# Mixture-of-experts tokens moved through a DRAM table of slots by indirect DMA in place of one-hot matmuls, with four slots of raw expert weights

**Trace summary.** The page is one execution under the profiler, slowest core; times in us unless marked ns, Lnnn a source line. Parts: engine busy times, 40 slices in busy tenths (PEclk is TensorE's granted clock), DMA queues, the critical chain, the costliest instruction groups (busy, mean ns, idle before and its releaser), DMA issues.

```text
span 1775.5 us, 21668 instructions
## 1 busy us (share of the span) xinstructions
PE 1655.8 (93%) x8183; PEld 1350.7 (76%) x8183; DVE 1130.1 (64%) x1247; ACT 884.5 (50%) x1059; POOL 49.0 (3%) x63
## 2 busy tenths in 40 slices
PE   4989999899999998998989999999999999999995
PEld 4986476689999944786868788787878778787783
DVE  3665212644443335636469798897879879798883
ACT  3453112443332313425357666676667766667671
POOL 2010000000000002000000000000000000000000
PEclk9999959989999998589889999999999999999997
DMA  7423411134444414010559898989989899898970
GB/s 245 143 96 101 162 55 60 54 99 147 142 133 148 140 67 151 1 48 1 184 211 353 287 359 292 353 304 335 350 280 366 283 366 336 295 355 295 356 282 31
DMA packets 288770, 366.87 MB, mean 207 GB/s; under 512 B 6051, under 2 KB 243190, under 8 KB 288710
## 3 DMA queue, kind: packets, MB, share of 16 engines
q1 hardware_dynamic: 286278, 358.15, 57.4%
q0 software_dynamic: 2432, 7.92, 1.4%
HBM read 361.59 MB, written 4.46 MB: 206 GB/s over the span
## 4 chain that ended last, share of the span: by engine, by line
PE 51%; DVE 4%; ACT 3%; issue 2%; POOL 0%; ACTq 0%; DVEq 0%
PE bank L1104 25%; PE bank L1118 12%; PE bank L756 3%; ACT part L1531 2%; PE bank L1086 2%; DVE part L2131 2%; PE bank L1035 1%; PE bank L1130 1%; PE bank L733 1%; PE bank L1009 1%; PE bank L1150 1%; PE bank L774 0%; DVE xg L2136 0%; DVE view L1661 0%; ACT ysb L1566 0%
## 5 line engine op out<-in xcount | busy, mean ns | idle before, releaser
L2131 DVE TENSOR_TENSOR part<-view,part 128x2048 fp32r<-128x2048 f32 x264 | 604.1, 2291 | 126.7 <-ACT part L1531 126.1
L1531 ACT ACTIVATE part<-view 128x2048 fp32r<-128x2048 f32 x264 | 504.3, 1914 | 134.9 <-PE bank L1104 132.3
L1104 PE MATMUL bank<-part,xg 128*128 128x512 f32 x2112 | 516.2, 401 | 18.3 <-DVE xg L2136 16.8
L1104 PEld LDWEIGHTS bank<-part,xg 128*128 128x128 f32 x2112 | 401.7, 193 | 107.9 <-DVE xg L2136 18.5
L1118 PE MATMUL bank<-part,hidT 128*128 128x512 f32 x1056 | 257.5, 393 | 6.6 <-DVE part L2131 6.6
L1118 PEld LDWEIGHTS bank<-part,hidT 128*128 128x128 f32 x1056 | 199.2, 189 | 51.2 <-DVE part L2131 9.8
L963 PE MATMUL bank<-hT,ffn_w 128*128 128x320 f32 x1056 | 157.4, 311 | 3.2 <-DVE hT L1656 3.1
L963 PEld LDWEIGHTS bank<-hT,ffn_w 128*128 128x128 f32 x1056 | 156.1, 189 | 4.8 <-issue 3.3
L756 PE MATMUL bank<-h,e_tile 128*128 128x320 f32 x576 | 90.3, 319 | 12.8 <-DVE h L1656 6.7
L756 PEld LDWEIGHTS bank<-h,e_tile 128*128 128x128 f32 x576 | 87.7, 194 | 15.2 <-DVE e_tile L1647 7.1
L733 PE MATMUL bank<-view,view 128*128 128x128 f32 (+4 forms) x369 | 59.4, 325 | 28.9 <-DMA view<-in_xattn_q_norm 14.0
(11 more groups left out here) (266 smaller groups left out, 1650.7 us busy)
## 6 DMA issues: line engine op xcount, KB each, us to landing
view<-in_moe_w SPq DMA_DIRECT2D x264, 1024.0 KB, 7.4
view<-in_ffn_w SPq DMA_DIRECT2D x44, 512.0 KB, 4.6
view<-in_even_w_in SPq DMA_DIRECT2D x6, 2048.0 KB, 14.8
view<-in_ffn_w SPq DMA_DIRECT2D x8, 1408.0 KB, 6.0
view<-in_attn_w_in SPq DMA_DIRECT2D x3, 2048.0 KB, 7.7
view<-in_xattn_w_k SPq DMA_DIRECT2D x2, 2048.0 KB, 9.7
view<-in_xattn_w_v SPq DMA_DIRECT2D x2, 2048.0 KB, 8.7
view<-in_even_w_out SPq DMA_DIRECT2D x2, 2048.0 KB, 9.0
```

The lines of the kernel that those rows point to most:

```text
L1104: ins = mm(H, xg[x][:, 4 * q + k], split(part[q][w], 4)[:, k], start=q == 0 and k == 0 and n == 0, stop=q == 1 and k == 3 and n == 2)
L1531: A(part[q][0], raw, ACT.Copy).then_inc(sg(f"split_hi{q}"), 1)
L2131: V.tensor_tensor(part[q][1], raw, part[q][0].bitcast(F32), ALU.subtract).then_inc(sg(f"split_lo{q}"), 1)
```

**Timings so far.**

- median of 3 runs: 1778.94 us (1778.65 to 1780.15)
- span of the profiled execution: 1775.5 us
- device time of the profiled execution: the page gives none beside its span
- PE busy: 1655.8 us, 93%
- DVE busy: 1130.1 us, 64%
- ACT busy: 884.5 us, 50%
- POOL busy: 49.0 us, 3%
- moved by DMA: 366.87 MB, mean 207 GB/s
- from the first expert matmul to the end: 901.9 to 1775.5 us

**Reference program.**

```python
def moe_swiglu(h, router, w1, w3, w2):
    logits = (h @ router).astype(F32)
    top_v, top_i = lax.top_k(logits, TOP_K)
    gates = jax.nn.softmax(top_v, axis=-1)
    gate_full = jnp.sum(jax.nn.one_hot(top_i, N_EXPERTS, dtype=F32) * gates[..., None], axis=-2)
    out = jnp.zeros(h.shape, F32)
    for e in range(N_EXPERTS):
        out = out + gate_full[..., e:e + 1] * swiglu(h, w1[e], w3[e], w2[e]).astype(F32)
    return out
```

**Change tried.** Tokens go through a DRAM tensor `slots` of 25 x 128 rows of 1024, one row for each slot of each pass and a spare block. POOL clears it with zeros in the first layer, behind its rope tables. Once the slot numbers `row_at` are known, six indirect DMAs (three blocks of tokens, two experts each) write `hnat`, now unsplit, to the slots. Each pass reads its 128 rows by one plain DMA into `xsel` (`load_slots`, one pass ahead), TensorE transposes them at the end of stage 9 (`turn_selected(i + 1)`), and the output, without gate, goes back to the same rows from `ysb` by another DMA. At the end six indirect DMAs bring each token's two rows to `picked`, DVE multiplies them by the gates and adds them to `xnat`, and SP writes three blocks out. `select`, `scatter`, the one-hot and gate work and their copies are gone. The raw weights have four slots in place of three (`DEEP`), so that the loads of stages 0, 1 and 2 wait for stages 8, 9 and 10 of the pass before, and the others for the stage four back.

```diff
-    WE = [view(ring_at + s * 6144, 4096) for s in range(3)]
-    WD = [view(ring_at + s * 6144 + 4096, 2048) for s in range(3)]
+    DEEP = 4
+    WE = [view(ring_at + s * 6144, 4096) for s in range(DEEP)]
+    WD = [view(ring_at + s * 6144 + 4096, 2048) for s in range(DEEP)]
...
+    picked = view(ring_at, 6 * D).rearrange("p (b k n) -> p b k n", b=3, k=2)
+    slots = nc.dram_tensor("slots", [(PASSES + 1) * P, D], F32, kind="Internal").ap()
...
+        def slot_done(n, j):
+            if j >= DEEP:
+                return n - DEEP + 1
+            return n - j - 10 + (j + (10 - j) // DEEP * DEEP)
...
-                sp.wait_ge(sg("split_lo1"), n + (-1, -1, -2)[s] if j < 3 else n - 2)
+                sp.wait_ge(sg("split_lo1"), slot_done(n, j))
...
+        for b, (t0, n) in enumerate(BLOCKS):
+            sp.wait_ge(sg("y_final"), b + 1)
+            to = a["y_prompt"][0, t0:t0 + n] if t0 < TP else a["y_sample"][0]
+            sp.dma_start(to, xnat[0:n, b]).then_inc(sg("y_written"), 16)
+        sp.wait_ge(sg("y_written"), 48)
...
     @block.gpsimd
...
         pool.wait_ge(sg("rope_tables"), 12)
+        pool.memset(zeros, 0.0).then_inc(sg("zeros_set"), 1)
+        pool.wait_ge(sg("zeros_set"), 1)
+        for n in range(5):
+            rows = slots[n * 5 * P:(n + 1) * 5 * P]
+            pool.dma_start(rows.rearrange("(p r) (q n) -> p (r q) n", p=P, n=P),
+                           zeros.unsqueeze(1).broadcast_to([P, rows.shape[0] // 16, P])).then_inc(sg("slots_cleared"), 16)
+            pool.wait_ge(sg("slots_cleared"), 16 * n + 16)
...
+        pool.wait_ge(sg("rows_ready"), 1)
+        for b, (t0, n) in enumerate(BLOCKS):
+            for k in range(2):
+                read(pool, ("hnat", b, k))
+            for k in range(2):
+                pool.indirect_dma_start(slots, bass.IndirectOffsetOnAxis(row_at[0:n, k, b:b + 1].bitcast(I32), 0),
+                                        hnat[0:n, b], None).then_inc(sg("scattered"), 16)
+        pool.wait_ge(sg("scattered"), 96)
+        def load_slots(i):
+            pool.dma_start(xsel, slots[bass.ds(i * P, P), :]).then_inc(sg("sel_loaded"), 16)
+        def move_slots(i):
+            pool.wait_ge(sg("turned"), 2 * i + 2)
+            load_slots(i + 1)
+            for half in range(2):
+                pool.wait_ge(sg(f"ysb_ready{half}"), i + 2)
+            pool.dma_start(slots[bass.ds(i * P, P), :], ysb).then_inc(sg("y_stored"), 16)
+            pool.wait_ge(sg("y_stored"), 16 * i + 16)
+            pool.sem_inc(sg("ysb_free"), 1)
+        load_slots(0)
+        with pool.Fori(0, E) as i:
+            move_slots(i)
...
+        for b, (t0, n) in enumerate(BLOCKS):
+            for k in range(2):
+                pool.indirect_dma_start(picked[0:n, b, k], None, slots,
+                                        bass.IndirectOffsetOnAxis(row_at[0:n, k, b:b + 1].bitcast(I32), 0)) \
+                    .then_inc(sg(f"picked{b}"), 16)
...
     @block.tensor
...
-        def select(i):
-            pe.wait_ge(sg("onehot"), 3 * i + 3)
+        def turn_selected(i):
+            pe.wait_ge(sg("sel_loaded"), 16 * i + 16)
             pe.wait_ge(sg("xg_low"), 2 * i + 1)
             for half in range(2):
-                for b, (t0, n) in enumerate(BLOCKS):
-                    for r in range(2):
-                        ins = mm(GA[half], onehot[0:n, b], hnat[r][0:n, b, half * 512:(half + 1) * 512],
-                                 start=b == 0 and r == 0, stop=b == 2 and r == 1)
...
-                if j in (2, 3, 4) and not first:
-                    scatter(i - 1, 2 * j - 4)
-                    scatter(i - 1, 2 * j - 3)
...
                 if j == 9:
-                    select(i + 1)
+                    turn_selected(i + 1)
...
-        def output_high(i):
+        def output_0(i):
             act.wait_ge(sg("part_used2"), 11 * i + 12)
-            act.wait_ge(sg("scat_ready"), i + 1)
-            for half in range(2):
-                A(ysb[0][:, half * 512:(half + 1) * 512], Y[half], ACT.Copy, scale=gslot).then_inc(sg("ysb_high"), 1)
+            act.wait_ge(sg("ysb_free"), i + 1)
+            A(ysb[:, 0:512], Y[0], ACT.Copy).then_inc(sg("ysb_ready0"), 1)
...
+        def output_1(i):
+            dve.wait_ge(sg("part_used2"), 11 * i + 12)
+            dve.wait_ge(sg("ysb_free"), i + 1)
+            V.tensor_copy(ysb[:, 512:1024], Y[1]).then_inc(sg("ysb_ready1"), 1)
...
+        for b, (t0, n) in enumerate(BLOCKS):
+            dve.wait_ge(sg(f"picked{b}"), 32)
+            x = xnat[0:n, b]
+            link(V.scalar_tensor_tensor(x, picked[0:n, b, 0], gsel[0:n, 2, b:b + 1], x, ALU.mult, ALU.add))
+            V.scalar_tensor_tensor(x, picked[0:n, b, 1], gsel[0:n, 3, b:b + 1], x, ALU.mult, ALU.add) \
+                .then_inc(sg("y_final"), 1)
```

More of the change, by code:

```diff
@@ L267, in build @@
     idxf = split(take(24), 3)
[L268 to L269 removed]
+    eq = take(48).rearrange("p (k b e) -> p k b e", k=2, b=3)
     chosen = split(take(24), 3)
[L271 to L272 removed]
     rank = split(take(24), 3)
+    over = take(48).rearrange("p (k b e) -> p k b e", k=2, b=3)
+    row = take(6).rearrange("p (k b) -> p k b", k=2)
+    row_at = take(6).rearrange("p (k b) -> p k b", k=2)
+    gsel = take(12).rearrange("p (n b) -> p n b", b=3)
     load = take(8)
     maxload = take(1)
[L276 removed]
     assert top[0] <= ARENA, top[0]
     top[0] = x_region
[L279 removed]
+    ysb = take(D)
     act1 = take(256)
@@ L414, in build @@
     plan_norm(5)
-    for b in range(3):
-        plan(("logit", b), "misc")
+    plan("logit", "misc")
     for b in range(3):
@@ L1121, in moe_down @@
             ins.then_inc(sg("part_used2"), 1)
-        def scatter(i, q):
-            b, half = divmod(q, 2)
-            if q < 2:
-                pe.wait_ge(sg(f"ysb_ready{half}"), i + 2)
-            pe.wait_ge(sg("scattered"), 6 * i + q)
-            for r in range(2):
-                ins = mm(O[q % 2], scat[:, b], ysb[r][:, half * 512:(half + 1) * 512], start=r == 0, stop=r == 1)
-            ins.then_inc(sg("scatter_done"), 1)
         def moe_pass(i, first=False):
-            if not first:
-                turn_selected(i)
             for j in range(11):
@@ new lines, in _ @@
+        out = full(dve, "rank")
+        link(V.tensor_copy(rank, split(out[:, 0:3 * E], 3)))
+        for k in range(2):
+            ins = V.tensor_scalar(over[:, k], rank, float(P * (k + 1)), float((E - 1) * P), ALU.is_ge, ALU.mult)
+        link(ins)
+        base = const[:, C_BASE:C_BASE + E].unsqueeze(1).broadcast_to([P, 3, E])
+        V.tensor_tensor(rank, rank, base, ALU.add).then_inc(freed("rank"), 1)
+        link(V.tensor_tensor(over[:, 0], over[:, 0], over[:, 1], ALU.add))
+        read(dve, "rank")
@@ L2112, in _ @@
+        link(V.tensor_tensor(rank, rank, over[:, 0], ALU.add))
+        for k in range(2):
+            ins = V.tensor_tensor(over[:, k], rank, eq[:, k], ALU.mult)
+        link(ins)
+        link(V.reduce_sum(row, over, axis=AX.X))
+        V.tensor_copy(row_at.bitcast(I32), row).then_inc(sg("rows_ready"), 1)
         out = full(dve, "load")
```

232 lines of the change are left out of this document (74 added, 158 removed).

**Forecast.** PE, busy 93% of the span, was taken as the bound. Passes -48.5, first pass -3.7, ahead of the passes +9.0 and end +6.5 sum to -36.7 us: 1742 us on the median's scale, range 1726 to 1765.

**After the run.** The kernel now needs 2.8% less time.

The changed kernel takes 1729.62 us (1728.23 to 1731.78), the kernel before 1779.55 in the same runs: ratio 0.9724, 95% interval 0.971 to 0.9739. Forecast were 1742 and 1726 to 1765. The span went from 1775.5 to 1726.7, by 48.8 us.

A forecast was written before the change was run, and what follows sets the result against it.

The forecast's parts named there:

- The passes: Seven passes, stage 10 to stage 10: each falls from 106.05 to 99.1 us, 6.93 less; -48.5 in all.
- the 4.10 us of stages 2 to 6: Extra time there from scatter, gates and transposed one-hots; all of it goes, and the stages fall to 8.43 us.
- the eviction: Eviction of `ysb` ahead of a weight part on ACT: halves on each engine, winning 0.5 of its 0.6 us.
- the turn: Stage 10 to stage 0: keeps its 3.44 us extra; PE idle 3.4 in place of 2.4, moved transposes win nothing.
- The first pass: It has no scatter; loses 3.37 - 1.04 at stage 9 and 1.4 of table work at stage 5: -3.7 us.
- The weights: Loads within the passes: 360 GB/s needed, 403 seen in a window; fourth slot is cover, no ACT waits, priced 0.
- Rival (b): In the passes the weights become the bound, at 358 GB/s or less: 1745 to 1765 us; 10 in 100.
- Ahead of the passes: Logits to first expert matmul: ranking, six scatters and slot read delay it from 901.9 to 910.9, +9.0 us.
- Rival (a): Twelve indirect DMAs at both ends decide, slower than before; break-even 4.1 us each, 1802 us at 6 each; 6 in 100.
- The end: Last eviction to the end: store, flag, six gathers, sums and last store take 26.15 in place of 19.65, +6.5 us.
- The clearing: POOL zeroing 13.1 MB between rope tables and sine products: done by 405 us, hidden, priced at 0.

The follow-up runs named there:

- the split turn: Changed kernel with the gathered tokens split into parts half by half, as soon as stage 10 has read that half: 1711.5 us, ratio 0.9651.
- the other run: Changed kernel with six plain DMAs of the same rows in place of the six indirect ones ahead of the passes: 1725.07 and 1740.81 us.
- the two second profiles: Kernel before and changed kernel, each profiled again word for word: logits to end 901.1 and 862.5 us, 38.6 less; medians 1777.72 and 1730.17 us.

**Why the prediction was right.**

**The passes.** The direction, the place and the mechanism were those forecast: the 4.10 us of stages 2 to 6 went whole, `select` went and left 0.88 for the transposes (1.04 forecast), the eviction gave 0.52 (0.5), the turn kept its length because `xg` and not the transposes sets it. A pass won 7.92 in place of 6.93. Of the difference 0.5 is the clock: the prediction had every turn at the lower of its two levels, and two of seven were not. The plain stage is 8.40 or 8.41 and not 8.43, some 0.25 in eleven, and the turn is 0.19 shorter. That the moved transposes win nothing at the turn held, and the run with them moved back shows that the move even costs 0.88 a pass, or 1.33 with the clock of that profile.

The first pass won 5.9 (3.7 forecast). Stages 5 and 9 gave 4.1, as forecast within 0.4. Stages 2 and 3, where DVE had the gate steps priced at nothing or below 1, gave 0.9; stage 0 lost 0.7; and stage 1 gave 1.6, since its 24 matmuls were at the lower clock before and not after (5.48 us above). Before:

```profile
911.76 7.07 PE bank L1104 x24
```

**The weights.** The price of 0 was right, the argument was not. The window of 403 GB/s was a burst of 5 us; what the engines sustain with these 1 KB runs is 368, at a share of 1.08. The changed kernel already asks 362. The same forecast would have failed for a pass 3 us shorter, as the split turn shows. Rival (b) was nearer than its chance said, though its limit was of the short runs and not of the memory.

**Ahead of the passes** is the term that was mis-sized: +9.0 forecast, +14.9 measured. `row_at` came 17.7 us after the logits (18.5 forecast). The scatters took 16.5 to land (12.5), the slot read 7.8 (5.0), and the 1.94 and 1.46 behind it were exact. With the weights held back they took 12.3 and 3.9: what the forecast had too low was the weights that run beside them. The issue of an indirect DMA, taken as 1.0 between 0.5 and 3, was 0.90 to 1.05 for four of the six, and 1.87 and 1.88 for two, which were issued while DVE made two low parts (882.45 to 886.9); the first, issued 0.08 us ahead of these, took 1.05. The Trainium skill ("SBUF — State Buffer", section "Who interferes with whom") says that a DVE instruction with two inputs in SBUF contends with a POOL instruction that reads SBUF. The trace agrees for POOL, 1.88 beside them and 0.91 after, while DVE's two took 4.49 together, no longer than elsewhere; the six plain DMAs of the other run, issued over the same stretch, took 0.54 each. Rival (a) needed 4.1.

**The end** was +5.4 (+6.5 forecast), by errors both ways. Shorter were the store, which landed after 2.9 us (4.7), the reading of the flag behind it, 1.7 (3.5), and the last store and the stop, 3.4 (6.3). Longer were the six gathers with their gaps, 7.2 (6.0), and the time from the last of them to the end of the last sum, 8.4 (4.6): the fourth gather took 6.65 us to land where the forecast had 2.0 for the last.

**The clearing** ended before 387 us (by 405 forecast) and hid, in the changed kernel and by itself: the dense layer was not stretched.

**What was not forecast** is 6.8 us ahead of the logits. The prediction took a spread of 0.1% from three runs, all of one group; one program's runs lie in two, some 10 us apart. Lower group against lower group (near 1768.4 and near 1729.5) is -39, close to the -36.7 of the sum and to what the two second profiles give from the logits on; the first comparison had four runs of the upper group before and four of the lower after. That -39 comes so near to -36.7 is in part luck: the passes won 9.1 us more than forecast in the first pair of profiles, and the stretch ahead of them lost 5.9 more. Why the changed kernel is so much more often in the lower group stays open: the clearing alone does not do it, and no other difference of the early part was tried.

**What to carry to other kernels.**

When one-hot matmuls on a full TensorE go to DMAs, the gain is what they cost there, and the price is paid at both ends, where the transfers stand alone on the path: 20.3 of 61.3 us were given back so. A DMA rate to rely on is read from a long window with the same run length, and the next bound may stand 2% behind the one that is removed. At a turn of a loop, ask which engine's order keeps the next input waiting; splitting that input by the half that is already free cost no memory and won more (2.6 us a pass) than moving the work that feeds it (1.3).

**What the runs showed of the hardware.**

The ceiling of the weight stream was 368 GB/s with two thirds of the bytes in runs of 1 KB, flat over slices of 43 us; with 8 KB runs at a larger distance it ran at 380 GB/s without a limit to be seen, and up to 420 in a slice. The page's DMA share reads 1.08 at that ceiling. An indirect DMA of 128 rows cost POOL 0.90 to 1.05 us to issue, a plain one of the same rows 0.54, and 1.88 was the cost of an indirect one issued while DVE worked on two inputs in SBUF. After the same 3.3 us of idle time TensorE began at the lower clock in five turns and not in two of one execution, 7.35 or 5.74 us for the same 24 matmuls. The runs of one program fall in two groups some 10 us apart; of nine kernels that are the same in the window attention (ten profiles), the granted clock there is 0.80 to 0.84 in nine profiles and 0.60 in one, a run of its upper group; no kernel was profiled in both.
